# An encoder block's output projection in split float32r parts, with its weight loads in another order

### What does this kernel compute?

```python
merged = jax.nn.sigmoid(g_a) * y_a + jax.nn.sigmoid(g_b) * y_b   # (1, 256, 1024)
x = x + merged @ w_o[l]                                          # w_o: 1024 x 1024, float32
h2 = rms_norm(x, norm2_g[l])
x = x + moe(h2, router_w[l], router_b[l], expert_w1[l], expert_b1[l], expert_w2[l], expert_b2[l])
# moe: 32 experts, 4 of them for each of the 256 tokens;
# w1 of one expert 1024 x 2048 (8 MB), w2 of one 1024 x 1024 (4 MB)
```

### Which lines change?

The projection's weights (`w_o_up`, `w_o_low`) and activations (`merged_up`, `merged_low`) are split as the other matmuls' operands are, and each product is made in three float32r passes by `in_parts`. `w_o_up` lies in tiles 4 and 5 of W1, and holds the two halves of the columns one after the other; `w_o_low` and `merged_low` are written in place of the whole; `merged_up` lies in tile 3 of W1B. The loads into tiles 4 and 5 of W1 and into tile 3 of W1B are sent later. The router's weights and the expert biases are sent ahead of `first_w1(0, 6, 1)`, and the biases are split between steps of the projection.

```diff
-
-
-
 
b
e
f
o
r
e
.
p
y

+
+
+
 
a
f
t
e
r
.
p
y

@
@
 
-
4
1
,
7
 
+
4
1
,
7
 
@
@

 
S
M
A
L
L
 
=
 
2
7
9
3

 
W
1
_
T
I
L
E
S
,
 
W
2
_
T
I
L
E
S
 
=
 
2
,
 
4

 
W
1
_
C
H
U
N
K
S
,
 
W
2
_
C
H
U
N
K
S
 
=
 
K
T
 
/
/
 
W
1
_
T
I
L
E
S
,
 
K
T
 
/
/
 
W
2
_
T
I
L
E
S

-
S
P
L
I
T
 
=
 
(
(
0
,
 
0
)
,
 
(
0
,
 
1
)
,
 
(
0
,
 
3
)
)

+
S
P
L
I
T
 
=
 
(
(
0
,
 
0
)
,
 
(
0
,
 
1
)
,
 
(
0
,
 
3
)
,
 
(
1
,
 
1
)
,
 
(
1
,
 
2
)
)

 
T
A
I
L
 
=
 
(
0
,
 
4
,
 
6
,
 
7
)

 
A
H
E
A
D
 
=
 
6

 
W
A
R
M
 
=
 
1
0

@
@
 
-
1
6
7
,
6
 
+
1
6
7
,
9
 
@
@

 
 
 
 
 
 
 
 
 
b
r
a
n
c
h
_
u
p
 
=
 
[
v
i
e
w
(
W
1
B
_
P
A
R
T
S
,
 
6
 
*
 
2
 
*
 
F
F
 
+
 
i
 
*
 
F
F
,
 
2
 
*
 
C
T
,
 
P
)
 
f
o
r
 
i
 
i
n
 
r
a
n
g
e
(
2
)
]

 
 
 
 
 
 
 
 
 
b
r
a
n
c
h
_
l
o
w
 
=
 
v
i
e
w
(
W
2
_
P
A
R
T
S
,
 
0
,
 
2
 
*
 
C
T
,
 
D
)

 
 
 
 
 
 
 
 
 
m
e
r
g
e
d
T
 
=
 
v
i
e
w
(
W
1
B
,
 
(
K
T
 
-
 
1
)
 
*
 
2
 
*
 
F
F
,
 
K
T
,
 
S
E
Q
)

+
 
 
 
 
 
 
 
 
m
e
r
g
e
d
_
u
p
,
 
m
e
r
g
e
d
_
l
o
w
 
=
 
v
i
e
w
(
W
1
B
_
P
A
R
T
S
,
 
3
 
*
 
2
 
*
 
F
F
,
 
K
T
,
 
S
E
Q
)
,
 
v
i
e
w
(
W
1
B
_
P
A
R
T
S
,
 
(
K
T
 
-
 
1
)
 
*
 
2
 
*
 
F
F
,
 
K
T
,
 
S
E
Q
)

+
 
 
 
 
 
 
 
 
w
_
o
_
u
p
 
=
 
v
i
e
w
(
W
1
_
P
A
R
T
S
,
 
4
 
*
 
2
 
*
 
F
F
,
 
K
T
,
 
5
1
2
)

+
 
 
 
 
 
 
 
 
w
_
o
_
l
o
w
 
=
 
[
v
i
e
w
(
W
1
_
P
A
R
T
S
,
 
i
 
*
 
4
0
9
6
,
 
K
T
,
 
5
1
2
)
 
f
o
r
 
i
 
i
n
 
r
a
n
g
e
(
2
)
]

 
 
 
 
 
 
 
 
 
w
1
b
_
s
b
 
=
 
v
i
e
w
(
W
1
B
,
 
0
,
 
K
T
,
 
2
 
*
 
F
F
)

 
 
 
 
 
 
 
 
 
w
1
_
o
f
 
=
 
(
w
1
b
_
s
b
,
 
w
1
_
s
b
)

 
 
 
 
 
 
 
 
 
w
2
_
l
a
s
t
 
=
 
v
i
e
w
(
W
1
B
,
 
0
,
 
K
T
,
 
D
)

@
@
 
-
2
6
6
,
6
 
+
2
6
9
,
8
 
@
@

 
 
 
 
 
 
 
 
 
g
a
t
e
_
u
p
_
w
,
 
g
a
t
e
_
l
o
w
_
w
,
 
b
r
a
n
c
h
_
u
p
_
w
,
 
b
r
a
n
c
h
_
l
o
w
_
w
 
=
 
(

 
 
 
 
 
 
 
 
 
 
 
 
 
s
e
m
(
n
)
 
f
o
r
 
n
 
i
n
 
(
"
g
a
t
e
_
u
p
_
w
"
,
 
"
g
a
t
e
_
l
o
w
_
w
"
,
 
"
b
r
a
n
c
h
_
u
p
_
w
"
,
 
"
b
r
a
n
c
h
_
l
o
w
_
w
"
)
)

 
 
 
 
 
 
 
 
 
g
a
t
e
_
m
m
,
 
y
_
m
m
,
 
s
i
g
_
r
e
a
d
y
,
 
m
e
r
g
e
d
 
=
 
s
e
m
(
"
g
a
t
e
_
m
m
"
)
,
 
s
e
m
(
"
y
_
m
m
"
)
,
 
s
e
m
(
"
s
i
g
_
r
e
a
d
y
"
)
,
 
s
e
m
(
"
m
e
r
g
e
d
"
)

+
 
 
 
 
 
 
 
 
m
e
r
g
e
d
_
u
p
_
w
,
 
m
e
r
g
e
d
_
l
o
w
_
w
,
 
w
o
_
u
p
_
w
,
 
w
o
_
l
o
w
_
w
,
 
w
o
_
u
s
e
d
,
 
x
1
_
h
a
l
f
 
=
 
(

+
 
 
 
 
 
 
 
 
 
 
 
 
s
e
m
(
n
)
 
f
o
r
 
n
 
i
n
 
(
"
m
e
r
g
e
d
_
u
p
_
w
"
,
 
"
m
e
r
g
e
d
_
l
o
w
_
w
"
,
 
"
w
o
_
u
p
_
w
"
,
 
"
w
o
_
l
o
w
_
w
"
,
 
"
w
o
_
u
s
e
d
"
,
 
"
x
1
_
h
a
l
f
"
)
)

 
 
 
 
 
 
 
 
 
x
1
_
m
m
,
 
x
1
_
r
e
a
d
y
,
 
x
1
_
s
q
,
 
h
2
_
r
e
a
d
y
,
 
x
1
_
t
r
,
 
x
1
T
_
r
e
a
d
y
 
=
 
(

 
 
 
 
 
 
 
 
 
 
 
 
 
s
e
m
(
n
)
 
f
o
r
 
n
 
i
n
 
(
"
x
1
_
m
m
"
,
 
"
x
1
_
r
e
a
d
y
"
,
 
"
x
1
_
s
q
"
,
 
"
h
2
_
r
e
a
d
y
"
,
 
"
x
1
_
t
r
"
,
 
"
x
1
T
_
r
e
a
d
y
"
)
)

 
 
 
 
 
 
 
 
 
l
o
g
i
t
_
m
m
,
 
n
t
o
p
_
r
e
a
d
y
,
 
e
w
_
r
e
a
d
y
,
 
m
a
s
k
_
r
e
a
d
y
,
 
r
a
n
k
_
m
m
,
 
c
o
u
n
t
_
r
e
a
d
y
 
=
 
(

@
@
 
-
3
6
3
,
1
6
 
+
3
6
8
,
1
2
 
@
@

 
 
 
 
 
 
 
 
 
 
 
 
 
 
 
 
 
 
 
 
 
f
o
r
 
i
 
i
n
 
r
a
n
g
e
(
2
)
:

 
 
 
 
 
 
 
 
 
 
 
 
 
 
 
 
 
 
 
 
 
 
 
 
 
s
p
.
d
m
a
_
s
t
a
r
t
(
w
_
o
_
s
b
[
i
]
,
 
r
o
w
s
(
w
_
o
[
0
]
)
[
:
,
 
:
,
 
5
1
2
 
*
 
i
:
5
1
2
 
*
 
i
 
+
 
5
1
2
]
)
.
t
h
e
n
_
i
n
c
(
w
o
_
i
n
[
i
]
,
 
1
6
)

 

-
 
 
 
 
 
 
 
 
 
 
 
 
 
 
 
 
 
 
 
 
s
p
.
w
a
i
t
_
g
e
(
g
a
t
e
_
m
m
,
 
3
 
*
 
K
T
 
/
/
 
4
)

-
 
 
 
 
 
 
 
 
 
 
 
 
 
 
 
 
 
 
 
 
f
i
r
s
t
_
w
1
(
1
,
 
4
,
 
2
)

 
 
 
 
 
 
 
 
 
 
 
 
 
 
 
 
 
 
 
 
 
s
p
.
w
a
i
t
_
g
e
(
g
a
t
e
_
m
m
,
 
K
T
)

-
 
 
 
 
 
 
 
 
 
 
 
 
 
 
 
 
 
 
 
 
f
i
r
s
t
_
w
1
(
0
,
 
3
,
 
1
)

 
 
 
 
 
 
 
 
 
 
 
 
 
 
 
 
 
 
 
 
 
f
i
r
s
t
_
w
1
(
0
,
 
4
,
 
2
)

 
 
 
 
 
 
 
 
 
 
 
 
 
 
 
 
 
 
 
 
 
s
p
.
w
a
i
t
_
g
e
(
w
1
_
u
s
e
d
[
1
]
,
 
K
T
 
/
/
 
2
)

 
 
 
 
 
 
 
 
 
 
 
 
 
 
 
 
 
 
 
 
 
f
i
r
s
t
_
w
1
(
1
,
 
6
,
 
2
)

 

 
 
 
 
 
 
 
 
 
 
 
 
 
 
 
 
 
 
 
 
 
s
p
.
w
a
i
t
_
g
e
(
y
_
m
m
,
 
K
T
)

-
 
 
 
 
 
 
 
 
 
 
 
 
 
 
 
 
 
 
 
 
f
i
r
s
t
_
w
1
(
0
,
 
6
,
 
1
)

 
 
 
 
 
 
 
 
 
 
 
 
 
 
 
 
 
 
 
 
 
s
p
.
d
m
a
_
s
t
a
r
t
(
r
w
_
s
b
,
 
r
o
w
s
(
r
o
u
t
e
r
_
w
[
0
]
)
)
.
t
h
e
n
_
i
n
c
(
r
o
u
t
e
r
_
i
n
,
 
1
6
)

 
 
 
 
 
 
 
 
 
 
 
 
 
 
 
 
 
 
 
 
 
f
o
r
 
g
 
i
n
 
r
a
n
g
e
(
4
)
:

 
 
 
 
 
 
 
 
 
 
 
 
 
 
 
 
 
 
 
 
 
 
 
 
 
i
,
 
r
o
w
s
_
g
,
 
l
a
n
d
e
d
 
=
 
g
 
%
 
2
,
 
s
l
i
c
e
(
g
 
*
 
E
X
P
E
R
T
S
,
 
(
g
 
+
 
1
)
 
*
 
E
X
P
E
R
T
S
)
,
 
b
_
i
n
_
u
p
 
i
f
 
g
 
<
 
2
 
e
l
s
e
 
b
_
i
n
_
l
o
w

@
@
 
-
3
8
0
,
1
5
 
+
3
8
1
,
2
2
 
@
@

 
 
 
 
 
 
 
 
 
 
 
 
 
 
 
 
 
 
 
 
 
 
 
 
 
 
 
 
 
 
 
 
 
 
 
 
 
 
e
x
p
e
r
t
_
b
1
[
0
]
.
r
e
a
r
r
a
n
g
e
(
"
e
 
(
s
 
h
 
n
)
 
-
>
 
e
 
s
 
h
 
n
"
,
 
s
=
2
,
 
h
=
2
)
[
:
,
 
:
,
 
i
,
 
:
]
)
.
t
h
e
n
_
i
n
c
(
l
a
n
d
e
d
,
 
1
6
)

 
 
 
 
 
 
 
 
 
 
 
 
 
 
 
 
 
 
 
 
 
 
 
 
 
s
p
.
d
m
a
_
s
t
a
r
t
(
b
2
_
s
b
[
r
o
w
s
_
g
,
 
:
]
,

 
 
 
 
 
 
 
 
 
 
 
 
 
 
 
 
 
 
 
 
 
 
 
 
 
 
 
 
 
 
 
 
 
 
 
 
 
 
e
x
p
e
r
t
_
b
2
[
0
]
.
r
e
a
r
r
a
n
g
e
(
"
e
 
(
h
 
n
)
 
-
>
 
e
 
h
 
n
"
,
 
h
=
2
)
[
:
,
 
i
,
 
:
]
)
.
t
h
e
n
_
i
n
c
(
l
a
n
d
e
d
,
 
1
6
)

+
 
 
 
 
 
 
 
 
 
 
 
 
 
 
 
 
 
 
 
 
f
i
r
s
t
_
w
1
(
0
,
 
6
,
 
1
)

 
 
 
 
 
 
 
 
 
 
 
 
 
 
 
 
 
 
 
 
 
l
o
a
d
_
w
2
(
0
,
 
0
)

 

 
 
 
 
 
 
 
 
 
 
 
 
 
 
 
 
 
 
 
 
 
s
p
.
w
a
i
t
_
g
e
(
w
1
_
u
s
e
d
[
1
]
,
 
3
 
*
 
K
T
 
/
/
 
4
)

 
 
 
 
 
 
 
 
 
 
 
 
 
 
 
 
 
 
 
 
 
f
i
r
s
t
_
w
1
(
1
,
 
0
,
 
2
)

 

+
 
 
 
 
 
 
 
 
 
 
 
 
 
 
 
 
 
 
 
 
s
p
.
w
a
i
t
_
g
e
(
x
1
_
h
a
l
f
,
 
1
)

+
 
 
 
 
 
 
 
 
 
 
 
 
 
 
 
 
 
 
 
 
f
i
r
s
t
_
w
1
(
1
,
 
2
,
 
1
)

+
 
 
 
 
 
 
 
 
 
 
 
 
 
 
 
 
 
 
 
 
f
i
r
s
t
_
w
1
(
1
,
 
4
,
 
1
)

+
 
 
 
 
 
 
 
 
 
 
 
 
 
 
 
 
 
 
 
 
s
p
.
w
a
i
t
_
g
e
(
x
1
_
m
m
,
 
4
)

+
 
 
 
 
 
 
 
 
 
 
 
 
 
 
 
 
 
 
 
 
f
i
r
s
t
_
w
1
(
0
,
 
3
,
 
1
)

+
 
 
 
 
 
 
 
 
 
 
 
 
 
 
 
 
 
 
 
 
f
i
r
s
t
_
w
1
(
0
,
 
7
,
 
1
)

+
 
 
 
 
 
 
 
 
 
 
 
 
 
 
 
 
 
 
 
 
f
i
r
s
t
_
w
1
(
1
,
 
3
,
 
1
)

+
 
 
 
 
 
 
 
 
 
 
 
 
 
 
 
 
 
 
 
 
f
i
r
s
t
_
w
1
(
1
,
 
5
,
 
1
)

 
 
 
 
 
 
 
 
 
 
 
 
 
 
 
 
 
 
 
 
 
s
p
.
w
a
i
t
_
g
e
(
w
1
_
u
s
e
d
[
0
]
,
 
K
T
)

-
 
 
 
 
 
 
 
 
 
 
 
 
 
 
 
 
 
 
 
 
f
i
r
s
t
_
w
1
(
0
,
 
7
,
 
1
)

 
 
 
 
 
 
 
 
 
 
 
 
 
 
 
 
 
 
 
 
 
s
p
.
w
a
i
t
_
g
e
(
w
1
_
u
s
e
d
[
1
]
,
 
K
T
)

-
 
 
 
 
 
 
 
 
 
 
 
 
 
 
 
 
 
 
 
 
f
i
r
s
t
_
w
1
(
1
,
 
2
,
 
2
)

 
 
 
 
 
 
 
 
 
 
 
 
 
 
 
 
 
e
l
s
e
:

 
 
 
 
 
 
 
 
 
 
 
 
 
 
 
 
 
 
 
 
 
s
p
.
w
a
i
t
_
g
e
(
w
2
_
u
s
e
d
,
 
c
 
*
 
(
P
A
I
R
S
 
*
 
2
 
*
 
K
T
)
 
+
 
K
T
)

 
 
 
 
 
 
 
 
 
 
 
 
 
 
 
 
 
 
 
 
 
l
o
a
d
_
w
1
(
0
,
 
0
)

@
@
 
-
6
4
4
,
1
9
 
+
6
5
2
,
4
4
 
@
@

 
 
 
 
 
 
 
 
 
 
 
 
 
g
a
t
e
s
_
u
p
p
e
r
(
3
)

 
 
 
 
 
 
 
 
 
 
 
 
 
g
a
t
e
_
s
i
g
m
o
i
d
(
1
)

 
 
 
 
 
 
 
 
 
 
 
 
 
b
r
a
n
c
h
e
s
_
u
p
p
e
r
(
2
)

+
 
 
 
 
 
 
 
 
 
 
 
 
d
e
f
 
w
o
_
u
p
p
e
r
(
i
,
 
k
,
 
t
i
l
e
s
)
:

+

+
 
 
 
 
 
 
 
 
 
 
 
 
 
 
 
 
a
c
t
.
w
a
i
t
_
g
e
(
w
o
_
i
n
[
i
]
,
 
1
6
)

+
 
 
 
 
 
 
 
 
 
 
 
 
 
 
 
 
i
f
 
i
 
=
=
 
0
:

+
 
 
 
 
 
 
 
 
 
 
 
 
 
 
 
 
 
 
 
 
a
c
t
.
w
a
i
t
_
g
e
(
g
a
t
e
_
m
m
,
 
3
 
*
 
K
T
 
/
/
 
4
)

+
 
 
 
 
 
 
 
 
 
 
 
 
 
 
 
 
e
l
i
f
 
k
 
+
 
t
i
l
e
s
 
<
 
K
T
:

+
 
 
 
 
 
 
 
 
 
 
 
 
 
 
 
 
 
 
 
 
a
c
t
.
w
a
i
t
_
g
e
(
w
o
_
u
s
e
d
,
 
k
 
+
 
t
i
l
e
s
)

+
 
 
 
 
 
 
 
 
 
 
 
 
 
 
 
 
e
l
s
e
:

+
 
 
 
 
 
 
 
 
 
 
 
 
 
 
 
 
 
 
 
 
a
c
t
.
w
a
i
t
_
g
e
(
x
1
_
m
m
,
 
2
)

+
 
 
 
 
 
 
 
 
 
 
 
 
 
 
 
 
u
p
p
e
r
(
w
_
o
_
u
p
[
:
,
 
k
:
k
 
+
 
t
i
l
e
s
,
 
:
]
,
 
w
_
o
_
s
b
[
i
]
[
:
,
 
k
:
k
 
+
 
t
i
l
e
s
,
 
:
]
)
.
t
h
e
n
_
i
n
c
(
w
o
_
u
p
_
w
,
 
1
)

+

+
 
 
 
 
 
 
 
 
 
 
 
 
d
e
f
 
m
e
r
g
e
d
_
u
p
p
e
r
(
d
,
 
t
i
l
e
s
)
:

+

+
 
 
 
 
 
 
 
 
 
 
 
 
 
 
 
 
a
c
t
.
w
a
i
t
_
g
e
(
g
a
t
e
_
m
m
,
 
K
T
)

+
 
 
 
 
 
 
 
 
 
 
 
 
 
 
 
 
a
c
t
.
w
a
i
t
_
g
e
(
m
e
r
g
e
d
,
 
d
 
+
 
t
i
l
e
s
)

+
 
 
 
 
 
 
 
 
 
 
 
 
 
 
 
 
u
p
p
e
r
(
m
e
r
g
e
d
_
u
p
[
:
,
 
d
:
d
 
+
 
t
i
l
e
s
,
 
:
]
,
 
m
e
r
g
e
d
T
[
:
,
 
d
:
d
 
+
 
t
i
l
e
s
,
 
:
]
)
.
t
h
e
n
_
i
n
c
(
m
e
r
g
e
d
_
u
p
_
w
,
 
1
)

+

 
 
 
 
 
 
 
 
 
 
 
 
 
f
o
r
 
d
 
i
n
 
r
a
n
g
e
(
2
,
 
K
T
)
:

 
 
 
 
 
 
 
 
 
 
 
 
 
 
 
 
 
g
a
t
e
_
s
i
g
m
o
i
d
(
d
)

 
 
 
 
 
 
 
 
 
 
 
 
 
 
 
 
 
i
f
 
d
 
+
 
1
 
<
 
K
T
:

 
 
 
 
 
 
 
 
 
 
 
 
 
 
 
 
 
 
 
 
 
b
r
a
n
c
h
e
s
_
u
p
p
e
r
(
d
 
+
 
1
)

 
 
 
 
 
 
 
 
 
 
 
 
 
 
 
 
 
i
f
 
d
 
+
 
2
 
<
 
K
T
:

 
 
 
 
 
 
 
 
 
 
 
 
 
 
 
 
 
 
 
 
 
g
a
t
e
s
_
u
p
p
e
r
(
d
 
+
 
2
)

-
 
 
 
 
 
 
 
 
 
 
 
 
a
c
t
.
w
a
i
t
_
g
e
(
g
a
t
e
_
m
m
,
 
K
T
)

-
 
 
 
 
 
 
 
 
 
 
 
 
a
c
t
.
w
a
i
t
_
g
e
(
b
_
i
n
_
l
o
w
,
 
6
4
)

-
 
 
 
 
 
```

(293 more changed lines are left out.)

3 lines of the change are left out of this document (removed).

### What does the profiler show before the change?

One profiled execution on the slowest core, in us unless ns is written; L12 is line 12 of the kernel. 1 busy time (PEld: TensorE's weight loads), 2 busy tenths in 40 slices (PEclk: granted clock), 3 DMA queues, 4 the chain that ended last, 5 costly groups with the idle time before them and its releaser, 6 DMA issues.

```text
span 1108.7 us, 12931 instructions
## 1 busy us (share of the span) xinstructions
PE 1039.8 (94%) x5144; PEld 481.9 (43%) x5144; DVE 313.7 (28%) x649; ACT 141.1 (13%) x244; POOL 15.9 (1%) x49
## 2 busy tenths in 40 slices
PE   8999999999999998989999999898989898989896
PEld 5888984533434342424343434242424242424232
DVE  5776533312121212121212121212122121312112
ACT  2366312100000000000000000000000000000000
POOL 1101000000000000000000000000000000000000
PEclk9999999999999999989999999999999999999999
DMA  8815958999999999999999999999999999999996
GB/s 325 282 33 208 334 231 329 350 430 427 427 429 428 427 430 429 427 417 406 433 427 429 430 427 427 430 429 428 429 429 428 428 430 427 429 429 427 428 429 253
DMA packets 46332, 432.25 MB, mean 390 GB/s; under 512 B 5185, under 2 KB 14434, under 8 KB 21346
## 3 DMA queue, kind: packets, MB, share of 16 engines
q1 hardware_dynamic: 46306, 431.90, 93.4%
HBM read 430.83 MB, written 1.05 MB: 390 GB/s over the span
## 4 chain that ended last, share of the span: by engine, by line
PE 69%; DMA 25%; DVE 3%; SPq 1%; ACT 1%; issue 1%; POOL 0%; ACTq 0%; DVEq 0%
PE bank L1029 27%; DMA W<-in_expert_w 21%; PE bank L1070 17%; PE bank L770 7%; PE bank L991 5%; PE bank L1099 5%; DMA W1B<-in_expert_w 3%; PE bank L800 1%; PE bank L1039 1%; PE bank L746 1%; SPq L379 1%; PE bank L916 1%; DVE OT L1477 1%; PE bank L924 1%; PE bank L901 1%
## 5 line engine op out<-in xcount | busy, mean ns | idle before, releaser
L1070 PE MATMUL bank<-W,W1B 128*64 128x512 f32 x976 | 222.3, 605 | 27.1 <-DMA W<-in_expert_w 27.0
L1029 PE MATMUL bank<-W1B,HT 128*64 128x512 f32 x1024 | 229.6, 597 | 14.5 <-DMA W1B<-in_expert_w 14.5
L1029 PE MATMUL bank<-W,HT 128*64 128x512 f32 x1024 | 227.0, 595 | 0.1
L1458 DVE TENSOR_SCALAR HT<-bank 128x512 f32<-128x512 f32 x32 | 22.1, 692 | 476.7 <-PE bank L1029 476.7
L1070 PEld LDWEIGHTS bank<-W,W1B 128*64 128x64 f32 x976 | 68.2, 139 | 168.9 <-issue 125.5
L1029 PEld LDWEIGHTS bank<-W1B,HT 128*64 128x64 f32 x1024 | 69.5, 137 | 157.1 <-issue 127.9
L1029 PEld LDWEIGHTS bank<-W,HT 128*64 128x64 f32 x1024 | 70.6, 137 | 138.1 <-issue 134.2
L1477 DVE COPY OT<-bank 64x512 f32<-64x512 f32 x32 | 21.9, 683 | 181.4 <-PE bank L1070 181.4
L1099 PE MATMUL bank<-OT,YB 128*128 128x512 f32 x128 | 58.7, 601 | 13.3 <-DVE OT L1477 13.3
L991 PEld LDWEIGHTS bank<-W1B,H 128*128 128x128 f32 x480 | 54.7, 192 | 12.2 <-issue 12.2
L681 ACT ACTIVATE W1B<-bank 128x512 f32<-128x512 f32 x31 | 18.5, 597 | 311.0 <-PE bank L1039 311.0
(11 more groups left out here) (214 smaller groups left out, 733.8 us busy)
## 6 DMA issues: line engine op xcount, KB each, us to landing
W<-in_expert_w SPq DMA_DIRECT2D x125, 2048.0 KB, 24.2
W1B<-in_expert_w SPq DMA_DIRECT2D x62, 2048.0 KB, 29.5
W<-in_w_in SPq DMA_DIRECT2D x8, 1024.0 KB, 11.9
W1B<-in_expert_w SPq DMA_DIRECT2D x7, 1024.0 KB, 6.7
W<-in_w_in SPq DMA_DIRECT2D x2, 2048.0 KB, 17.4
W<-in_w_o SPq DMA_DIRECT2D x2, 2048.0 KB, 12.9
W1B<-in_w_in SPq DMA_DIRECT2D x1, 2048.0 KB, 24.3
HELD_W<-in_expert_w SPq DMA_DIRECT2D x1, 2048.0 KB, 14.0
```

What stands on the lines that cost most here:

```text
L1029: last = pe.matmul(dst[g * CH:(g + 1) * CH, :], xT[:, k, a * CH:(a + 1) * CH], w1_of[a][:, k, at:at + 512], start=False, stop=True, skip_g ...
L1070: last = pe.matmul((LAST_Y if tail else YP)[i * CH:(i + 1) * CH, :], (last_actT if tail else actT)[:, q, g * CH:(g + 1) * CH], src[:, k, 5 ...
L1458: dve.tensor_scalar(gate_sb, GATE[:, :], LIMIT, None, ALU.min).then_inc(gate_ready, 1)
```

### What were the times without the change?

| | |
|---|---|
| median of 3 runs | 1109.27 us (1108.73 to 1111.18) |
| profiled execution: its time / its span | 1110.75 us / 1108.7 us |
| granted TensorE clock | 0.995 |
| TensorE (PE) busy | 1039.8 us, 94% of the span |
| VectorE (DVE), ScalarE (ACT) busy | 313.7 us (28%), 141.1 us (13%) |
| bytes moved by DMA | 432.25 MB, mean 390 GB/s |
| chain that ended last | PE 69%, DMA 25%, DVE 3% |

### Did it help?

The kernel needs nearly the same time, 0.36% less.

| | before | after |
|---|---|---|
| median on one set of runs (11 each) | 1110.45 us (1108.73 to 1113.6) | 1106.66 us (1105.74 to 1108.91) |
| ratio after / before | | 0.9964, 95% interval 0.9955 to 0.9974 |
| span of the profiled execution | 1108.7 us | 1104.2 us |
| projection on TensorE | 28.0 us | 22.6 us |
| first freed tile of expert 0 is loaded anew | 203.47 us | 199.41 us |

The ratio means 4.0 us, with an interval of 2.9 to 5.0 us. A second set of runs gave 0.9963.

A forecast was written before the change was run, and what follows sets the result against it. The prediction took the transfers to bound the kernel from the first experts on. Late bytes cost 4.9 us and closed gaps save 7.7 us, together -2.8 us, for a forecast of 1106.5 us, between 1103.8 and 1109.6.

The forecast's parts named there:

- The transfers bound the kernel from the first experts on: From the first experts until the tail, DMA engines at share about 1.0, 426 to 430 GB/s; TensorE waits 27 and 14.5 us.
- The projection takes 21 to 22.5 us in place of 28.0, and starts 2.5 us later behind the splits: Output projection: 96 single passes replace 64 instructions at 0.437 us; VectorE's splits after 157.28 us take 2.3 + 1.8 us.
- Expert 0 starts 4 to 5 us sooner, all of it from the projection: At the projection's end: shorter passes, less the later start, let expert 0 start about 4 to 5 us sooner.
- The sum, 4.9 us for 2 MB sent late less 7.7 us of gaps closed, -2.8 us: Transfers: 2 MB sent before around 140 to 145 us cost 4.9 us; gaps closed at 188 to 222 us save 7.7.
- Fewer bytes still to carry move the end by themselves: Once transfers run without gaps, what they still have to carry moves the end; 2 MB cost 4.9 us at 428 GB/s.
- The slower side, 1114 us if the splits ran long: Splits run long, gaps stay, 2 MB cost all 4.9 us: 1114 us; slower by over 0.2% had chance 0.07.

### Why was the prediction right, and where its steps were not?

The main cause of the gain (ratio 0.9964, 0.9955 to 0.9974, or 4.0 us): from the first experts to a wait near 475 us the transfers set the pace, which run at 428 GB/s in both kernels, and the changed kernel has 1.0 MB more delivered by 212 us (1.1 MB in a second profile of it). The expert weights for which TensorE waits near 475 us came 2.75 us sooner (2.99 in the second profile). It got ahead because the projection let go of its buffers and expert 0 freed its first tile 4.1 us sooner (3.0 in the second profile), so that the transfers no longer stood still. These 2.75 to 2.99 us are what the traces show; for the rest of the 4.0 us no cause is shown.

- **The transfers bound the kernel from the first experts on.** Right, but for one place near 513 us (below). When two of the projection's three passes were left out, expert 0 freed its first tile another 4.2 us sooner, and the ratio fell only from 0.9964 to 0.9949 (0.9931 to 0.9967), 1.7 us, and not clear of noise.
- **The projection takes 21 to 22.5 us in place of 28.0, and starts 2.5 us later behind the splits.** It took 22.6 us in one profile and 24.2 us in the other, and waited 2.4 us in both. The Trainium skill, "FP8 and Floating Point Precision", section "TensorE Precision Notes", has true float32 as 4 passes through the array; the trace fits this, in that one float32 product is two instructions of 0.437 us, four times 0.218 us. A single float32r pass measured 0.235 us, so that three passes cost 0.81 of the float32 product, not 0.75.
- **Expert 0 starts 4 to 5 us sooner, all of it from the projection.** The prediction's own terms (28.0, less 21 to 22.5, less 2.5) give 3.0 to 4.5 us; measured by the first freed tile it was 4.1 and 3.0 us. The reason was half of it. Sending and splitting the constants sooner, put alone on the kernel before, moved the release by 1.5 us and the ratio to 0.9982: VectorE had stood waiting for the expert biases with the first finished sum behind it, and TensorE waited 2.1 us, now 0.7. The projection's own part is the rest, 2.6 us in the first profile (28.0 - 22.6, less 2.4 of the wait and 0.5 by which that stretch began later there, is 2.5) and 1.5 us in the second (28.0 - 24.2 - 2.4 is 1.4). This part is worked out: no run has the split projection alone.
- **The sum, 4.9 us for 2 MB sent late less 7.7 us of gaps closed, -2.8 us.** The gaps closed came to 2.91 MB or 6.8 us, and the late bytes to 1.90 MB or 4.4 us, together -2.4 us (7.6 and 5.0 us, -2.6, in the second profile); the weights near 475 us came 2.75 and 2.99 us sooner. That the time of 1106.5 us was met by the median of 1106.66 us is partly luck: it was counted from 1109.27 us, a median of three runs, where eleven runs give 1110.45, so that the gain was 4.0 us and not 2.8.
- **Fewer bytes still to carry move the end by themselves.** This step failed. With those 2 MB sent at their old time (the upper part of w_o kept in w_o's own place to make room, passes and splits the same in number and size) the ratio was 0.996 against 0.9964. The buffers were then full by the time of the release, and the transfers lost in standing still what the 2 MB had taken. Two limits compete: the bytes still to send when the queue never runs dry, and the moment at which expert 0 frees its first tile when it does. With the 2 MB early and a one-pass projection together the ratio was 0.9932, with one pass alone 0.9949 (the intervals touch; the weights near 475 us came 1.5 us sooner): only with an earlier release do the early bytes have room. So the changed kernel lies near where both limits meet.
- **The slower side, 1114 us if the splits ran long.** Not met: the splits cost one wait of 2.4 us.

Not foreseen was a second place where TensorE sets the pace. Near 513 us, where SyncE goes from one loop of loads to the next, the queue waits for TensorE to free w2, in every kernel. From that issue to the end of the span were 592.6 to 593.7 us in eight profiles. Between the wait near 475 us and this issue a profile takes either about 36 us (35.9 to 36.2) or about 37.3 us (37.2 to 37.5), and the two profiles of the changed kernel show both. The whole of this difference lies in the 32 matmuls right behind the wait: they are done 8.5 to 8.8 us after it in the first kind and 9.8 to 10.1 us in the second, and from their end to the issue are 27.4 us in all eight. So 1.2 us of the 4.5 us between the profiled spans of 1108.7 and 1104.2 us are of this kind and not the change's doing. Whether the rest of the difference between the medians (4.0 us) and the weights' 2.75 to 2.99 us is more than noise stays open; the interval begins at 2.9 us, and the fastest executions of the two kernels, 1108.73 and 1105.74 us, differ by 3.0.

### What carries over to other kernels?

Where buffers are filled ahead of a stage that the transfers bound, ask for two times: when the queue would be through if it never ran dry, and when the first buffer comes free. In this kernel the later one held, and a load sent early into a gap was worth nothing while that was the second one. Count megabytes up to a fixed time rather than adding prices of single loads and gaps. And look for an engine that waits in its order for a small, late transfer (here the biases) with the critical result already lying behind it.

### What did the runs show of the hardware?

The 32 matmuls behind the wait near 475 us took 8.8 us in one profile of the changed kernel and 9.8 us in the other, 10.0 us in the kernel before. The granted clock is the reason. Windows of 2 us from the end of the wait, of the kernel before and then of the changed kernel's first profile:

```profile
478.14:480.14 2.00, 2.00 (x6) 0.76 (x8) 0.00 (x0) 0.00 (x0) 0.00 (x0) 0.50 1.04 442
480.14:482.14 2.00, 2.00 (x6) 0.47 (x4) 0.29 (x1) 0.00 (x0) 0.00 (x0) 0.50 0.98 418
482.14:484.14 2.00, 2.00 (x8) 0.55 (x6) 0.00 (x0) 0.00 (x0) 0.00 (x0) 0.55 1.00 426
484.14:486.14 2.00, 2.00 (x12) 0.63 (x10) 0.00 (x0) 0.00 (x0) 0.00 (x0) 1.00 1.03 377
```

```profile
475.39:477.39 2.00, 2.00 (x6) 0.77 (x8) 0.00 (x0) 0.00 (x0) 0.00 (x0) 0.50 1.02 434
477.39:479.39 2.00, 2.00 (x8) 0.50 (x7) 0.29 (x1) 0.00 (x0) 0.00 (x0) 0.64 0.96 410
479.39:481.39 2.00, 2.00 (x12) 0.58 (x10) 0.00 (x0) 0.00 (x0) 0.00 (x0) 1.00 0.96 410
```

The trace agrees in that these low stretches lie behind a wait, here of 3.8 and 3.6 us. But not every such wait brings one: with only the experts' loads moved, on the kernel before, TensorE waited 3.85 us at the same place, and the clock was 1.00 in the 4 us behind it. Behind the wait of 2.4 us ahead of the projection it stayed at 1.00 in one profile of the changed kernel and was 0.50 from 164.4 to 166.4 us in the other, which is where the 24.2 us come from. In a stage that the transfers bind, a low stretch cost something only where, as near 513 us, the queue runs short soon after.

Leaving work out of TensorE has such a price too: at one pass the 32 projection matmuls, which wait for the splits between them, took 10.2 us, 0.32 us each against 0.235 us, at a granted clock of 0.81 between 165 and 192 us.

Small transfers wait for the large ones sent ahead of them. SyncE's first issue of a bias (128 KB) took 8.9 us when it had sent 6 MB of weights since 154 us, 4.9 and 5.4 us with 5 MB, and 2.4 to 3.4 us with 4 MB.
